# Four layer norms: sums of squares taken from the uncentred tiles, and half of the mean subtraction moved to GpSimd

**Profiler page.** The page is one execution under the profiler, slowest core; times in us unless marked ns, Lnnn a source line. Parts: engine busy times, 40 slices in busy tenths (PEclk is TensorE's granted clock), DMA queues, the critical chain, the costliest instruction groups (busy, mean ns, idle before and its releaser), DMA issues.

```text
span 3207.9 us, 50055 instructions
## 1 busy us (share of the span) xinstructions
PE 3144.8 (98%) x16578; PEld 2524.4 (79%) x16578; DVE 2022.3 (63%) x4168; ACT 1005.7 (31%) x2242; POOL 1731.1 (54%) x1555
## 2 busy tenths in 40 slices
PE   8999999999999999999999999999999999999998
PEld 7787888877777788886446888878888688788887
DVE  6686667865555576786447554466677534376776
ACT  3443333122222333302326343123330334223310
POOL 4353887762221488783001433448879432478877
PEclk9999999999999999999999999999999999999999
DMA  3223222211111222321210111222232111222231
GB/s 125 95 84 128 79 86 105 87 60 60 53 53 40 99 86 99 106 79 47 72 46 30 63 59 59 79 79 92 97 109 73 67 59 67 80 79 87 99 105 53
DMA packets 68771, 250.63 MB, mean 78 GB/s; under 512 B 7568, under 2 KB 7568, under 8 KB 68544
## 3 DMA queue, kind: packets, MB, share of 16 engines
q1 hardware_dynamic: 68544, 247.72, 22.5%
HBM read 245.59 MB, written 2.10 MB: 77 GB/s over the span
## 4 chain that ended last, share of the span: by engine, by line
PE 87%; DVE 4%; POOL 3%; ACT 2%; issue 2%; DMA 0%; DVEq 0%; SPq 0%; POOLq 0%; ACTq 0%
PE psum L2710 36%; PE psum L2757 15%; PE psum L806 6%; PE psum L2647 5%; PE psum L2946 4%; PE psum L2238 3%; POOL scratch L3872 3%; PE psum L1771 3%; PE psum L1798 2%; PE psum L2263 1%; PE psum L838 1%; PE psum L2958 1%; PE psum L1825 1%; PE psum L876 1%; ACT scratch L1485 1%
## 5 line engine op out<-in xcount | busy, mean ns | idle before, releaser
L3872 POOL TENSOR_TENSOR scratch<-scratch 128x512 f32<-128x512 f32 (+1 forms) x616 | 685.4, 1123 | 164.4 <-DVE scratch L3520 57.8
L2710 PE MATMUL psum<-scratch 128*128 128x256 f32 (+2 forms) x3168 | 766.1, 382 | 0.8 <-DVE stream L3647 0.5
L2710 PEld LDWEIGHTS psum<-scratch 128*128 128x128 f32 x3168 | 598.5, 190 | 97.6 <-DVE stream L3647 7.4
L3569 DVE TENSOR_TENSOR scratch<-scratch,psum 128x256 f32<-128x256 f32 (+2 forms) x720 | 297.9, 421 | 193.3 <-PE psum L2710 174.4
L3537 DVE SCALAR_TENSOR_TENSOR psum<-scratch,params,psum 128x256 f32<-128x256 f32 (+2 forms) x704 | 311.9, 484 | 51.0 <-ACT psum L3134 51.0
L3154 ACT ACTIVATE scratch<-psum 128x256 f32<-128x256 f32 (+2 forms) x320 | 122.8, 385 | 381.3 <-PE psum L2710 377.2
L3872 POOL TENSOR_TENSOR scratch<-w_ring,scratch 128x512 f32<-128x512 f32 (+1 forms) x196 | 223.0, 1144 | 11.0
L3647 DVE TENSOR_TENSOR stream<-stream,psum 128x256 f32<-128x256 f32 (+1 forms) x416 | 166.7, 417 | 91.0 <-PE psum L2710 87.9
L3872 POOL TENSOR_TENSOR scratch<-w_ring 128x512 f32<-128x512 f32 x168 | 194.3, 1156 | 50.7 <-PE psum L2710 46.5
L2710 PE MATMUL psum<-acts,scratch 128*128 128x256 f32 (+2 forms) x832 | 216.5, 383 | 1.9 <-POOL scratch L3872 1.4
L2757 PE MATMUL psum<-scratch 128*128 128x256 f32 (+2 forms) x960 | 215.8, 381 | 0.2
(11 more groups left out here) (551 smaller groups left out, 6046.0 us busy)
## 6 DMA issues: line engine op xcount, KB each, us to landing
w_ring<-units SPq DMA_DIRECT2D x335, 512.0 KB, 3.7
scratch<-units SPq DMA_DIRECT2D x128, 512.0 KB, 4.4
residual<-x_t SPq DMA_DIRECT2D x4, 528.0 KB, 6.5
out_t<-residual SPq DMA_DIRECT2D x2, 512.0 KB, 3.4
out_t<-residual SPq DMA_DIRECT2D x1, 768.0 KB, 4.3
params<-cols SPq DMA_DIRECT2D x1, 568.5 KB, 10.9
out_t<-residual SPq DMA_DIRECT2D x1, 256.0 KB, 3.3
gate_w_sb<-gate_w SPq DMA_DIRECT2D x1, 96.0 KB, 10.3
```

The source lines that it names most:

```text
L2710: mm = nc.tensor.matmul(PS[:, bank, 0:H], weights(q), moving(q), start=(opens and q == 0), stop=(q == 1), skip_group_check=True)
L3569: v.tensor_tensor(row, row, PS[:, rank_bank(j, at), 0:H], ALU.add if sign > 0 else ALU.subtract).then_inc(r_later, 1)
L3872: g.tensor_tensor(blocks([RANK_BUFFERS + o for o, _, _ in sums]), blocks([a for _, a, _ in sums]), blocks([e for _, _, e in sums]), ALU.ad ...
```

**Timings so far.**

| what | value |
|---|---|
| median of 3 runs | 3212.2 us (3204.46 to 3213.67) |
| the profiled execution | 3209.7 us |
| span of its instructions | 3207.9 us |
| TensorE busy | 3144.8 us (98%) |
| VectorE, GpSimd, ScalarE busy | 2022.3, 1731.1, 1005.7 us |
| mean granted TensorE clock | 0.997 |

**Task.**

```python
def layer_norm(x, g, b):
    xf = x.astype(jnp.float32)
    mu = jnp.mean(xf, axis=-1, keepdims=True)
    var = jnp.mean(jnp.square(xf - mu), axis=-1, keepdims=True)
    y = (xf - mu) * lax.rsqrt(var + LN_EPS)
    return (y * g.astype(jnp.float32) + b.astype(jnp.float32)).astype(x.dtype)

...
        h = layer_norm(DN_ALPHA * h + mix, ln1_g[layer], ln1_b[layer])
        ffn = conv_ffn(h, f_w_in[layer], f_conv_w[layer], f_conv_b[layer], f_w_out[layer])
        h = layer_norm(DN_ALPHA * h + ffn, ln2_g[layer], ln2_b[layer])
```

**Modification.**

- ScalarE squares the uncentred tiles of Z as soon as a projection has finished each of them, before the mean is known. The order of tiles is `ln_order`.
- TensorE takes sixteen groups of four small products in one run: eight for the mean and eight for the mean square, in two PSUM banks.
- The variance is the mean square less the squared mean. ScalarE squares the mean (one small instruction more), VectorE subtracts (one more), ScalarE takes the root.
- VectorE copies the spread mean to SBUF (LN_MEAN). GpSimd subtracts it from the tiles 4 to 7 (`LN_FAR`, `ln_pool`). VectorE subtracts from the tiles 0 to 3, the first from the copy and the others from PSUM, and scales all eight without the gain. ScalarE applies gain and bias in its last pass.
- Each tile of a projection is awaited by its own last sum (`z_ready`).
- GpSimd clears the padding of the feed-forward (VectorE did). In ffn0 and ffn1 it makes the eight weight sums in the order `LN_FED_SUMS`, and waits for VectorE's second activation sum before the fifth. It waited for VectorE's eight subtractions before the first of them; now `ln_pool` stands ahead of them in its queue.
- A product with constants stands between the four products 1 of q = 0 that follow a norm (`paced`).

`LN_POOL_SUMS` is empty, so GpSimd adds up nothing for the norms.

```diff
+LN_FED = {BODIES[_name]: CHUNKS[_name] for _name in ("ffn0", "ffn1")}
+LN_FED_SUMS = ((1, 0), (2, 0), (1, 1), (2, 1), (3, 0), (3, 1), (4, 0), (4, 1))
...
+        LN_SUMMED, LN_FAR = KD // 2, (4, 5, 6, 7)
+        LN_ORDER = {True: (0, 1, 2, 3, 6, 5, 4, 7), False: (0, 1, 2, 3, 5, 7, 4, 6)}
+        LN_POOL_SUMS = ()
+        LN_MEAN = scratch(4256, T1)
...
-            return q_added, add_done(0, last - 1 + k // 4, "12", (k // 2) % 2)
+            return q_added, add_done(0, last - 1 + k // 4, "22" if k % 2 else "12", (k // 2) % 2)
...
                     for k in range(h):
+                        if paced and q == 0 and p == 1 and k > 0:
+                            constants(2)
...
                 if centred:
-                    for k in range(KD):
-                        pe.wait_ge(*z_ready(name, k))
-                        for g in range(4):
-                            mm = nc.tensor.matmul(mean_squares(name, T)[32 * g:32 * g + 32], MEANW[:, 0, 0:32], Z[:, k, n * g:n * g + n],
-                                                  start=(k == 0), stop=(k == KD - 1), skip_group_check=True)
-                    mm.then_inc(shared("mean", name), 1)
+                        for k in early:
+                            mean_of(k, k == early[0])
+                    mean_of(order[4])
+                    mean_of(order[5])
+                        for k in early:
+                            square_of(k, k == early[0])
+                    square_of(order[4])
+                    mean_of(order[6])
+                    square_of(order[5])
+                    mean_of(order[7]).then_inc(shared("mean", name), 1)
+                    square_of(order[6])
+                    square_of(order[7]).then_inc(shared("var", name), 1)
                     pe.wait_ge(*when(name, "mu", 1))
-                    spread(means(T)).then_inc(shared("spread_mu", name), 1)
+                    spread(means(T), spread_means(name, T)).then_inc(shared("spread_mu", name), 1)
                     busy(3)
+                    pe.wait_ge(*when(name, "rec", 1))
+                    spread(roots(T), spread_roots(name, T)).then_inc(shared("spread", name), 1)
+                    busy(3)
+                    return
...
+                    for n_th, k in enumerate(ln_order(norm_of)):
+                        if n_th == KD // 2:
+                            root_table(norm_of)
+                        act.wait_ge(*z_ready(norm_of, k))
+                        nc.scalar.activation(scratch(SQ_AT, KD, T)[:, k, :], Z[:, k, 0:T], ACT.Square).then_inc(shared("sq", norm_of), 1)
...
+                    nc.scalar.activation(squared_means(T), mean_squares(name, T), ACT.Square).then_inc(mean_squared(name)[0], 1)
+                    act.wait_ge(*variance(name))
+                    nc.scalar.activation(roots(T), roots(T), ACT.Sqrt, bias=SMALL[:, eps:eps + 1]).then_inc(shared("std", name), 1)
+                    for k in range(KD):
+                        act.wait_ge(*when(name, "sc", k + 1))
+                        nc.scalar.activation(x_of(name, k, 0, T), Z[:, k, 0:T], ACT.Identity, bias=ln_col(name, "b", k),
+                                             scale=ln_col(name, "g", k)).then_inc(shared("x", name), 1)
...
+                dve.wait_ge(*when(name, "var", 1))
+                dve.wait_ge(*mean_squared(name))
+                v.tensor_tensor(roots(T), square_sums(name, T), squared_means(T), ALU.subtract).then_inc(variance(name)[0], 1)
                 dve.wait_ge(*when(name, "spread_mu", 1))
+                v.tensor_copy(by_quarter(LN_MEAN[:, 0:T]), spread_means(name, T)).then_inc(mean_kept(name)[0], 1)
+                dve.wait_ge(*when(name, "std", 1))
+                v.reciprocal(roots(T), roots(T)).then_inc(shared("rec", name), 1)
+                dve.wait_ge(*mean_kept(name))
+                centred(0, by_quarter(LN_MEAN[:, 0:T]))
+                dve.wait_ge(*when(name, "spread", 1))
                 for k in range(KD):
+                    if 0 < k < near:
+                        centred(k, spread_means(name, T))
+                    if k < near:
+                        dve.wait_ge(*centred_by(name, k))
+                    else:
+                        dve.wait_ge(*far_centred(name, LN_FAR.index(k) + 1))
+                    v.tensor_tensor(by_quarter(Z[:, k, 0:T]), by_quarter(Z[:, k, 0:T]), spread_roots(name, T), ALU.mult).then_inc(shared("sc", name), 1)
...
+                if isinstance(i, int) and b + i in LN_FED:
+                    loaded_rows(0)
+                    loaded_rows(1)
+                    for n, q in LN_FED_SUMS:
+                        if (n, q) == (3, 0):
+                            pool.wait_ge(q_moving, moving_ready(LN_FED[b + i], 2))
+                        combination(n, q)
+                    return
...
+                pool.wait_ge(*mean_kept(name))
+                for k in LN_FAR:
+                    pool.wait_ge(*ln_squared(name, k))
+                    g.tensor_tensor(Z[:, k, 0:T], Z[:, k, 0:T], LN_MEAN[:, 0:T], ALU.subtract).then_inc(far_centred(name, 1)[0], 1)
...
             down("lru_out")
+            ln_pool("lru")
             down("ffn0")
+            ln_pool("ffn0")
             fox_pool(pool)
             down("fox_out")
+            ln_pool("fox")
             down("ffn1")
+            ln_pool("ffn1")
             ssd_pool(pool, c)
```

More of the change, by code:

```diff
@@ L803, in product @@
                 for k in range(4):
+                    if Q == 0 and p == 1 and k > 0:
+                        nc.tensor.matmul(PS[:, 1, 0:2 * P], ONES[:, :], MEANW[:, 0:2, :].rearrange("p a b -> p (a b)"), start=True, stop=True)
                     if Q == 0 and p in (1, 2):
@@ L2712, in rank, with constants, quads @@
                     mm.then_inc(r_product, 1)
-            def quads(i, b, u0, h, T, chunk, src, ready=None, products=PRODUCTS, after=None):
+            def constants(bank):
+                nc.tensor.matmul(PS[:, bank, 0:2 * P], ONES[:, :], MEANW[:, 0:2, :].rearrange("p a b -> p (a b)"), start=True, stop=True)
+            def quads(i, b, u0, h, T, chunk, src, ready=None, products=PRODUCTS, after=None, paced=False):
                 H = T // 2
@@ L2832, in norm, with summed_up, mean_of @@
-                    mm.then_inc(shared("mean", name), 1)
+                    order = ln_order(name)
+                    def summed_up(into, tile, first, last):
+                        for g in range(4):
+                            mm = nc.tensor.matmul(into[32 * g:32 * g + 32], MEANW[:, 0, 0:32], tile[:, n * g:n * g + n],
+                                                  start=first, stop=last, skip_group_check=True)
+                        return mm
+                    def mean_of(k, first=False):
+                        pe.wait_ge(*z_ready(name, k))
+                        return summed_up(mean_squares(name, T), Z[:, k, 0:T], first, k == order[-1])
@@ new lines, in square_of @@
+                    def square_of(k, first=False):
+                        pe.wait_ge(*ln_squared(name, k))
+                        return summed_up(square_sums(name, T), scratch(SQ_AT, KD, T)[:, k, :], first, k == order[-1])
+                    early = order[0:LN_SUMMED]
+                    if name in LN_POOL_SUMS:
+                        pe.wait_ge(*z_summed(name))
+                        summed_up(mean_squares(name, T), NORM_MU[:, 0:T], True, False)
+                    else:
+                        for k in early:
+                            mean_of(k, k == early[0])
@@ L2875, in norm @@
                 pe.wait_ge(*when(name, "rec", 1))
-                spread(roots(T)).then_inc(shared("spread", name), 1)
-                busy(3 if centred else 0 if along or summed else 2)
+                spread(roots(T), spread_roots(name, T)).then_inc(shared("spread", name), 1)
+                busy(0 if along or summed else 2)
                 if summed:
@@ L3105, in norm, with ln_col @@
                 nc.scalar.activation(roots(T), mean_squares(name, T), ACT.Sqrt, bias=SMALL[:, eps:eps + 1]).then_inc(shared("std", name), 1)
-                if centred:
-                    for k in range(KD):
-                        act.wait_ge(*when(name, "sc", k + 1))
-                        nc.scalar.activation(x_of(name, k, 0, T), Z[:, k, 0:T], ACT.Identity, bias=bias_col(name, k)).then_inc(shared("x", name), 1)
-            def bias_col(name, k):
-                return {"lru": col("ln1_b", k), "ffn0": col("ln2_b", k), "fox": col("ln1_b", 8 + k), "ffn1": col("ln2_b", 8 + k)}[name]
+            def ln_col(name, what, k):
+                which, k0 = {"lru": ("ln1_", 0), "ffn0": ("ln2_", 0), "fox": ("ln1_", 8), "ffn1": ("ln2_", 8)}[name]
+                return col(which + what, k0 + k)
             def ffn(n, T, T_out):
@@ L3735, in _ @@
             down("lru_out", T1)
-            ln("lru", "ln1_g", 0)
+            ln("lru")
             ffn(0, T1, "lru", T1)
-            ln("ffn0", "ln2_g", 0)
+            ln("ffn0")
             fox_dve(dve, c)
```

(11 more changed lines are left out.)

89 lines of the change are left out of this document (71 added, 18 removed).

**Outcome.** The edit hardly moved the run time (+0.23%).

The change makes the kernel slightly slower. Its median time is 3215.78 us (3212.55 to 3219.18, 15 runs) and that of the kernel before 3207.59 us (3204.46 to 3216.28, 15 runs); the ratio is 1.0023, with a 95% interval of 1.0016 to 1.0030, or 5 to 10 us. It lies inside the 0.3% that the prediction took as no change. The forecast was 3219 us, with a range from 3205 to 3228, and a sum of +8.4 us on the profiled execution; the medians differ by 8.2.

What follows compares the result with a forecast made beforehand. TensorE, busy 98% of the span, was taken as the bound. Terms 2.5 + 2.5 - 1.35 + 3.75 + 1.0 gave +8.4 us on the profiled 3209.7, so 3218.1; 3219 was taken, between that and 3220.6, range 3205 to 3228.

Steps and rivals of the forecast that it cites:

- The norm, -2.2 us: In each norm, the last scaled tile comes 2.2 us earlier; in lru at T+15.3.
- The two FFNs, +2.5 each: lru to ffn0 and fox to ffn1: GpSimd's weight sums delay VectorE's activation sums, so TensorE loses 2.5 us each.
- The attention, -1.35 us: ffn0 to the attention: VectorE's first activation sum and product 6 come sooner, gaining 1.35 us; bounds -2.2 and 0.
- Mixin, +3.75 us: ffn1 to mixin: GpSimd's subtractions delay its constants and squares, so TensorE loses 3.75 us; bounds -2 and +4.2.
- The clock, +1.0 us: Behind ffn1's norm, nearly idle TensorE risks half clock, costing 1.0 us; bounds 0 and 3.4.
- second rival: The clock falls behind ffn1's norm for some 7 us of work: +3.4 instead of +1.0, 3223 us; chance 0.18.

Runs made afterwards that it cites:

- the spare sums: Kernel before, with GpSimd making the first weight sum of ffn0 and ffn1 five times instead of once: 3214.41 us, ratio 1.0017.
- the run with fillers: Kernel after, with nineteen filler products with constants on TensorE where it waits behind ffn1's norm: 3214.79 us, ratio 1.0017.
- the wait alone: Kernel before, with only the new order of weight sums and GpSimd's wait ahead of the fifth in ffn0 and ffn1: 3210.30 us, ratio 1.0010.
- no subtraction and no wait: Kernel after, with VectorE centring all eight tiles and no GpSimd wait ahead of the fifth weight sum: 3212.22 us, ratio 1.0010.
- two tiles without wait and fillers: Kernel after, GpSimd centring two tiles in lru and fox, four in ffn0, none in ffn1; mixin constants ahead, no wait, no fillers: 3210.01 us, ratio 1.0010.

**Why the prediction was right, and where it wasn't.**

**The norm, -2.2 us.** The last tile came 1.9 us sooner in ffn0 (T+15.59) and ffn1 (T+15.23), and 1.2 in fox (T+15.97). In lru it came at T+17.26, 0.2 us sooner than before, where 15.3 was forecast. The gap of 1.40 us that hangs on the count of instructions took most of that. VectorE's copy took 0.71, as estimated, and its first subtraction 1.14, so it stood about 0.5, where the prediction's own times (T+6.2 to T+6.6) give 0.4. Product 6 of lru, forecast at T+19.0, came at T+20.33; fox's came at T+18.95.

**The two FFNs, +2.5 each.** Measured 2.32 and 1.67 at the nineteenth product. The mechanism, GpSimd's weight sums in the way of VectorE's activation sums, is shown in the rows and by the spare sums. The step behind it was incomplete in two points. It put the wait ahead of the fifth weight sum, which the diff adds, at nothing in the sum, and named it only in the upper bound as 1.3 us more; this wait alone costs 2.3 and 2.6 us at the nineteenth product (by profile), and the change without it 3.8 and 2.3, of which lru's slower norm in that run is a part. Either suffices, and so taking one of them away brought under a microsecond. And the price was mis-sized: 1.26 us for each sum in the way. The four sums lengthened lru's stretch from the second sum to the eighteen from 12.05 to 15.68 us, 0.91 us each. That lru's T+35.34 met the forecast of T+35.3 is luck, two errors that cancel: VectorE began 1.3 us later, and stood 1.4 less.

The Trainium skill, "SBUF — State Buffer", section "Who interferes with whom", counts two such instructions as a conflict and calls a conflict an exclusive lock. The rows agree in kind: sums of both engines take turns. The time that VectorE loses, 0.91 us for each, is less than a whole sum of GpSimd's (1.27), and GpSimd loses too: two of its sums took 4.46 us.

**The attention, -1.35 us.** Measured -1.9 (product 6 from T+20.17 to T+18.27). The term holds a slip: four subtractions of 1.3 us from T+5.3 on end at T+10.5, and the prediction went on with T+11.1. Measured was T+10.7. GpSimd's four sums ended at T+15.7, level with ScalarE's last tile, so VectorE's first sum waited for the tile alone; that is near the bound given, -2.2. The table's -2.23 is to be read with the clock. Near the end of this stretch the granted clock falls in every run but the one in which VectorE centres all eight tiles of every norm and GpSimd doesn't wait, where it falls at the start; from 1010 to 1040 its mean is 0.89 in some and 0.94 in others, whatever the kernel. At 0.89 the stretch took 390.05 and 389.74 us with the norm of before and 387.67 to 387.92 with the new one (five runs, the kernel after among them); at 0.94 it took 388.14 and 386.29 to 386.55 (five). At equal clock the difference is 1.6 to 2.4 us, which fits product 6's 1.9, and the lower clock costs a profile 1.1 to 1.9 us here.

**Mixin, +3.75 us.** The first square came 4.42 us later: GpSimd's constants took 6.8 us, not 6.0, as the last two of them now fell on VectorE's squares from SBUF (its copy took 2.35 us instead of 1.89). With the clock kept up, by the run with fillers, the eighth square ended 4.15 us later than before; that is this term's measure. Moving the constants ahead took back 3.1 us.

**The clock, +1.0 us.** It was mis-sized. From 1487 to 1497 the granted clock was 0.5, and keeping TensorE busy gave back 1.9 us at the eighth square. In the sum it nearly cancels, since a drop of the kernel before doesn't occur in the one after:

```profile
1519.00:1523.00 4.00, 4.00 (x13) 2.66 (x13) 2.55 (x4) 0.29 (x1) 0.00 (x0) 0.57 0.00 0
```

```profile
1519.00:1523.00 4.00, 4.00 (x11) 1.73 (x10) 3.86 (x8) 0.59 (x2) 0.00 (x0) 1.00 0.21 84
```

The first is the kernel before, the second the kernel after. The loss at the eighth square's end was 6.05 us (T+26.51 for T+20.46), in the whole stretch 4.71. Behind the drop, TensorE's records are 4.37 us late, so the drop gave back 1.7. The other profiles bear this out. In four runs the clock falls at this place too (the wait alone, no subtraction and no wait, the fillers, two tiles without wait and fillers), and there TensorE's distance to the kernel before changes by at most 0.02 us. In the nine others it doesn't fall, and they gain 1.7 us each. So between these two profiles the clock was in the end worth 0.2 us. The Trainium skill, "TensorE: Matmul & The Clock Gate", section "What's actually happening", has an idle array go to half clock; this is borne out at this place. The second rival's mechanism is real, at half its price.

**The sum.** The terms were 2.5, 2.5, -1.35, 3.75 and 1.0; measured, 2.3, 1.7, -1.9, 4.15 and 1.9 less the 1.7 of the drop that fell away, and 0.3 that come later in the second block. That is +6.8, inside the timed 5 to 10 us. That the sum of +8.4 met the 8.2 between the medians so closely is partly luck. The forecast of 3219 lay 3.2 us above the measured time mostly because its base, the median of three runs, was 4.6 us above that of the fifteen. What stays open: why lru's gap is 1.40 us and fox's 0.38. DMA traffic doesn't tell them apart: from 286 to 288 it was 406 GB/s, and 412 from 1079 to 1081.

**What to carry to other kernels.**

Before giving an idle engine more work, follow its queue to the next thing that another engine waits for: GpSimd was idle in the norm, but what it did next then fell on VectorE's sums in the FFNs and on TensorE's wait in mixin. A wait that orders work by need can move it into the way of another engine whose operands lie in SBUF too. Two such causes hide each other, so take both away in one run as well as each alone. Fillers for the clock must be re-cut when the wait they cover changes, and their gain is to be read well behind the place, since the clock can fall later instead. Before two profiles are subtracted, compare each with its own kernel's median and its clock stretch by stretch.

**What the runs showed of the hardware.**

- TensorE can stand 0.4 to 1.7 us inside a run of very small products for which the profile names no wait; the place moves with the number of TensorE instructions ahead (fox: 32 records more ahead, 32 records earlier), and it can vanish (lru) or grow (fox, 0.38 to 1.20 us).
- In the run with the wait alone VectorE's pair of 528-column sums took 3.46 us beside two sums of GpSimd and 1.32 alone, about 1 us for each.
- In the kernel after the granted clock fell to 0.50 behind 1482 to 1486, in which TensorE did 0.17 us of work, and was back at 1.00 from 1498 on. With fillers it was 1.00 here and 0.57 from 1522 to 1526.
- Profiles of kernels with the same norm in ffn0 differ by 1.1 to 1.9 us in the stretch behind it, along with the granted clock near its end (mean of 0.89 against 0.94 from 1010 to 1040).
